# Expert weights in a ring of four: gate and up loaded after an expert's first products, down after its second

## The diff under test

`load_expert` is cut into `load_up` (gate and up) and `load_down`. For experts 4 to 15, SyncE now issues gate and up of expert n+1 when the first products of the expert four ahead of it in the ring's order (n-3) are done, and after that down of expert n when the second products of expert n-4 are done; then it waits for all of expert n to land, as before.

```diff
 def load_expert(sp, a, m, n):
+    load_up(sp, a, m, n)
+    load_down(sp, a, m, n)
+
+
+def load_up(sp, a, m, n):
...
     sp.dma_start(up[:, :, 0:FF], wg_d[e, :, :, :]).then_inc(m.expert_in[r], 16)
     sp.dma_start(up[:, :, FF:2 * FF], wu_d[e, :, :, :]).then_inc(m.expert_in[r], 16)
+
+
+def load_down(sp, a, m, n):
...
     sp.dma_start(down, wd_d[e, :, :, :]).then_inc(m.expert_in[r], 16)
...
             landed(RING - 1)
+            def last_place(n):
+                return sp.value_load(m.cum[0:1, n - RING:n - RING + 1], min_val=0, max_val=SLOTS)
+
+            def next_up(n):
+
+                sp.wait_ge(up_done, last_place(n))
+                load_up(sp, a, m, n)
+
+            def next_down(n):
+
+                sp.wait_ge(tile_done, last_place(n) + 1)
+                load_down(sp, a, m, n)
+                landed(n)
+            next_up(RING)
             for n in range(RING, NE):
-                done = sp.value_load(m.cum[0:1, n - RING:n - RING + 1], min_val=0, max_val=SLOTS)
-                sp.wait_ge(tile_done, done + 1)
-                load_expert(sp, a, m, n)
-                landed(n)
+                if n + 1 < NE:
+                    next_up(n + 1)
+                next_down(n)
```

More of the change, by code:

```diff
@@ L175, in load_expert @@
 def load_expert(sp, a, m, n):
+    load_up(sp, a, m, n)
+    load_down(sp, a, m, n)
+def load_up(sp, a, m, n):
     e, r = n % NG * EG + n // NG, n % RING
     up = m.ring[:, r * UP:r * UP + UP].rearrange("p (k f) -> p k f", k=KD)
-    down = m.ring[:, RING * UP + r * DOWN:RING * UP + r * DOWN + DOWN].rearrange("p (f n) -> p f n", f=FC)
     wg_d = a.w_gate[0, :, :, :].rearrange("e (k p) f -> e p k f", p=128)
     wu_d = a.w_up[0, :, :, :].rearrange("e (k p) f -> e p k f", p=128)
-    wd_d = a.w_down[0, :, :, :].rearrange("e (k p) n -> e p k n", p=128)
     sp.dma_start(up[:, :, 0:FF], wg_d[e, :, :, :]).then_inc(m.expert_in[r], 16)
     sp.dma_start(up[:, :, FF:2 * FF], wu_d[e, :, :, :]).then_inc(m.expert_in[r], 16)
+def load_down(sp, a, m, n):
+    e, r = n % NG * EG + n // NG, n % RING
+    down = m.ring[:, RING * UP + r * DOWN:RING * UP + r * DOWN + DOWN].rearrange("p (f n) -> p f n", f=FC)
+    wd_d = a.w_down[0, :, :, :].rearrange("e (k p) n -> e p k n", p=128)
     sp.dma_start(down, wd_d[e, :, :, :]).then_inc(m.expert_in[r], 16)
```

## The computation

```python
# xn (tokens, 1024); w_gate, w_up (16, 1024, 256); w_down (16, 256, 1024); all float32
h = silu(einsum("btd,edf->btef", xn, w_gate)) * einsum("btd,edf->btef", xn, w_up)
h = h * gates[..., None]              # nonzero for two experts of each token
return einsum("btef,efd->btd", h, w_down)
```

## Baseline

| | |
|---|---|
| runs | 1344.59 us median, 1341.58 to 1351.52 |
| profiled execution | 1346.16 us, span 1344.2 us |
| TensorE (PE) busy | 1117.5 us, 83% of the span |
| VectorE, ScalarE, GpSimd busy | 572.7, 460.5, 302.1 us |
| up products, line 2335 | 400 records, 183.9 us, 614 ns each |
| down products, line 2367 | 200 records, 90.2 us, 594 ns each |
| DMA moved | 210.55 MB, mean 157 GB/s |
| granted TensorE clock | 0.915 of full, mean |

### Profiler output for the unedited kernel

One profiled execution on the slowest core, in us unless ns is written; L12 is line 12 of the kernel. 1 busy time (PEld: TensorE's weight loads), 2 busy tenths in 40 slices (PEclk: granted clock), 3 DMA queues, 4 the chain that ended last, 5 costly groups with the idle time before them and its releaser, 6 DMA issues. The chain is left out here.

```text
span 1344.2 us, 24209 instructions
## 1 busy us (share of the span) xinstructions
PE 1117.5 (83%) x9100; PEld 834.5 (62%) x9100; DVE 572.7 (43%) x1023; ACT 460.5 (34%) x885; POOL 302.1 (22%) x323
## 2 busy tenths in 40 slices
PE   6989998798999999167776877799929989998885
PEld 6989997577787878045554555588715434443342
DVE  5412011454445554678887874422272212223220
ACT  8011100554444444466767574321200101111111
POOL 4300000000000000322333220532011332335543
PEclk9999999699998999578888789899959989999998
DMA  6321111202121030699898992963415698888311
GB/s 200 97 63 48 49 33 31 82 34 97 48 81 63 17 113 18 223 320 326 298 340 291 350 305 80 323 239 126 169 48 182 167 288 262 247 254 248 59 26 21
DMA packets 165871, 210.55 MB, mean 157 GB/s; under 512 B 24029, under 2 KB 112606, under 8 KB 165762
## 3 DMA queue, kind: packets, MB, share of 16 engines
q1 hardware_dynamic: 144514, 168.70, 38.1%
q0 software_dynamic: 18176, 34.29, 9.8%
q10 hardware_dynamic: 3072, 6.03, 1.2%
HBM read 179.68 MB, written 60.82 MB: 179 GB/s over the span
## 5 line engine op out<-in xcount | busy, mean ns | idle before, releaser
L2335 PE MATMUL ps<-ring,e_xgT 128*128 x400 | 183.9, 614 | 21.0 <-issue 15.0
L2335 PEld LDWEIGHTS ps<-ring,e_xgT 128*128 128x128 f32 x400 | 76.8, 197 | 113.1 <-issue 113.1
L640 PE MATMUL ps<-xh,a_wh 128*128 128x384 f32 (+1 forms) x288 | 100.9, 350 | 6.1 <-ACT a_ro L799 3.3
L640 PE MATMUL ps<-xl,a_wh 128*128 128x384 f32 (+1 forms) x288 | 97.0, 337 | 0.0
L640 PE MATMUL ps<-xh,a_wl 128*128 128x384 f32 (+1 forms) x288 | 96.8, 336 | 0.0
L2367 PE MATMUL ps<-ring,e_hT 128*128 x200 | 90.2, 594 | 3.4 <-DVE e_oE L2448 1.7
L2405 ACT ACTIVATE e_sg<-ps 128x256 f32<-128x256 f32 x32 | 12.2, 382 | 232.7 <-PE ps L2335 232.7
L2292 POOL DMA_INDIRECT out_y_prompt<-e_oE,slot_to x32 | 50.5, 1578 | 163.3 <-issue 133.2
L2441 DVE TENSOR_TENSOR e_hid<-e_sg,ps 128x256 f32<-128x256 f32 x32 | 13.4, 419 | 169.9 <-ACT e_sg L2405 169.9
L1186 POOL TENSOR_TENSOR h_X<-h_X,h_q 128x256 f32<-128x256 f32 (+1 forms) x56 | 44.8, 812 | 175.0 <-ACT h_X L1454 123.6
L354 PE MATMUL ps<-p_wvh,xh 128*128 128x256 f32 (+1 forms) x288 | 81.6, 283 | 0.4 <-POOL xl L308 0.4
(11 more groups left out here) (380 smaller groups left out, 2465.8 us busy)
## 6 DMA issues: line engine op xcount, KB each, us to landing
d_K<-in_cache_k SPq DMA_DIRECT2D x128, 256.0 KB, 4.1
d_V<-in_cache_v SPq DMA_DIRECT2D x128, 256.0 KB, 5.7
ring<-in_w_gate SPq DMA_DIRECT2D x16, 1024.0 KB, 6.9
ring<-in_w_up SPq DMA_DIRECT2D x16, 1024.0 KB, 10.6
ring<-in_w_down SPq DMA_DIRECT2D x16, 1024.0 KB, 12.9
zT<-a_zs POOLq DMA_DIRECT2D x12, 544.0 KB, 3.0
a_w<-in_w_in SPq DMA_DIRECT2D x12, 512.0 KB, 3.8
n_xb<-in_x_prompt SPq DMA_DIRECT2D x8, 512.0 KB, 5.9
```

Source lines behind the costliest of these rows:

```text
L640: ins = pe.matmul(m.ps[:, 7, 0:w0], left[:, n, k, :], right[:, k, c0:c0 + w0], start=(k == 0 and j == 0), stop=(k == KD - 1 and j == 2))
L2335: ins = pe.matmul(m.ps[:, 2 + u, :], xgT[:, u, k, :], up_k[:, bass.ds(r * KD + k, 1), :].squeeze(1), start=(k == 0), stop=(k == KD - 1))
```

## On the chip

The edit hardly moved the run time (-0.47%).

The changed kernel takes 1341.12 us, the median of 19 runs, beside 1346.34 us, the median of 19, for the kernel before: a ratio of 0.9953 with a 95% interval of 0.9935 to 0.997, that is 6.3 us less (0.0047 of 1346.34; the interval gives 4.0 to 8.8). One execution of 4908.77 us is left out of the ratio, though not out of the median; the others lie between 1333.38 and 1345.01 us. The two medians by themselves are 5.2 us apart.

A forecast was written before the change was run, and what follows sets the result against it. TensorE was taken to set the pace in the expert stage. Removing 6.0 us of weight waits and 2.1 us of slow clock gives 8.1 us, plus 0.3 us where the next products start cold: 1336.5 us, range 1330 to 1345.

The forecast's parts named there:

- TensorE sets the pace: Expert stage: one tile costs TensorE 11.4 us, back to back; weights take only its waits on SyncE's semaphore, 6.0 us.
- The unexplained idle time before up products: TensorE's idle time before up products that no releaser explains: 15.0 us, forecast to stay.
- the chain of three loads: Recycled-ring loads issued at 1074.3, 1087.0, 1104.0 us; first gate and up could start about 1047, next pair about 1060.
- Landings of these three loads: Forecast near 1079, 1092, 1106 us, against 1085.3, 1102.2, 1116.7 before; TensorE wants them at 1085, 1097, 1109.
- So the waits should go: TensorE's two waits for weights in the expert stage, 6.0 us together, were forecast to vanish through earlier landings.
- the 6.0 us: TensorE's two waits for SyncE before the change: 5.3 us at the ninth tile, 0.7 us one tile on.
- the way to a slower kernel: SyncE issues in order: a busy expert delays down by 11.4 us per tile; about 1360 us; slower by over 1%: 0.05.
- 2.1 us of slow clock behind the long wait: Ninth tile's up products after its 5.3 us wait: 9.17 us instead of 7.03 at a lower clock; forecast saved.
- 8.1 us in sum: Forecast saving in the expert stage: 6.0 us of waiting plus 2.1 us of slow clock behind the long wait.

## Looking back

### Why the prediction was right, and where one step of it missed

The main cause: with gate and up loaded as soon as the first products of the expert four back are done, the weights of the ninth tile land before TensorE wants them. That took away a wait of 5.3 us and 2.1 us of slow products behind it, less 1.4 us by which another wait grew, 5.9 us in the traces. The kernel takes 6.3 us less (ratio 0.9953, 0.9935 to 0.997). With the early start alone, and no load issued ahead of an expert's landing, it took 1339.53 us (ratio 0.9936) and no tile lost time to weights; with the issue ahead alone and the old wait it took 1417.62 us (ratio 1.052).

- *TensorE sets the pace, and weights cost only what stands against SyncE's semaphore, and the slow clock behind it.* Held. With the loads of experts 4 to 15 left out, the stage from its first up product to the end took 324.0 us, beside 324.8 us for the change and 333.0 us before. The unexplained idle time before up products (15.0 us before) stayed at 14.5 us without any of these loads.
- *In the chain of three loads, those of experts 5, 6 and 7, the first pair of gate and up starts 26 us earlier and the next at about 49 us after the stage begins.* Held: the pair that the prediction put 36 us behind the first up product went out after 34.7 us, and the next, put at 49 us, after 49.3 us.
- *Landings of these three loads near 1079, 1092 and 1106 us.* The stage began 5.9 us later in the new trace; less that, they landed at 1077.1, 1091.4 and 1109.4 us. Two held. The third was late. Its last 1 MB, the down weights of expert 7, went out at 1095.1 us on the same count, so a landing at 1106 gave it 10.9 us; it took 14.2 us, because 2 MB for the next expert had been issued 3 us before it.
- *So the waits should go.* This is the step that failed, by that third landing. TensorE came for those weights at 1107.4 us, a little before the forecast 1109; with a landing at 1106 there would still have been no wait, and with 1109.4 there was one of 2.2 us, so 2.2 of the 6.0 us stayed. The forecast named this order, the next expert's pair ahead of this expert's down weights, as the way to a slower kernel, but priced it only as a wait of SyncE for a busy expert and not as a queue of bytes. With the two issues exchanged, the same transfer landed after 7.4 us, and the wait was gone. The Trainium skill, DMA: Bandwidth & Descriptors, section Queues, rings and completion order, says that each DMA engine takes the descriptors of a ring in their order; 14.2 against 7.4 us agrees.
- *2.1 us of slow clock behind the long wait.* Held: the ninth tile's up products take 7.03 us where they took 9.17.
- *8.1 us in sum, 1336.5 us.* Measured: 6.3 us (4.0 to 8.8) and 1341.12 us. Of the 4.6 us between the two times, 1.75 us is the kernel before, whose median is 1346.34 us over its 19 runs and was 1344.59 over the first 3; 2.2 us is the wait that stayed; the rest is below what the runs resolve.
- *The way to about 1360 us, down weights held back by an expert of three or more tiles.* It was not put to the test. With the two issues exchanged, the down weights of experts 4 to 15 went out right after the second products of tiles 1, 3, 4, 5, 6, 7, 8, 10, 11, 13, 14 and 16 (counted from 0), so none of the experts 0 to 11, for which these loads wait, has more than two tiles in this routing. What a late release can cost shows with the stricter wait for second products: 62.1 us of waits for weights.

### What to carry to other kernels

Release each part of a ring's slot at the last reader of that part: two thirds of these weights were free two tiles before the rest, and that alone was enough to close a 5 us hole. When an in-order issuer takes on two streams of transfers, put the one that is needed first ahead in the queue, and count what is issued just before a transfer into its time; the same 1 MB took 7.4 or 14.2 us here by that order. Where the work ahead of the changed stage varies by more than the effect, compare traces from a fixed event of the stage: the first up product of the expert stage fell between 1006.0 and 1017.1 us in these traces.

### What the runs showed of the hardware

The clock took different turns after waits of similar length. The windows of the kernel before (us, then its length, busy us and count of each engine, then PEclk, the granted clock, DMA share and GB/s), around the 5.3 us wait of the ninth tile:

```profile
1097.20:1102.40 5.20, 0.00 (x0) 0.00 (x0) 1.26 (x2) 0.00 (x0) 3.91 (x3) 0.74 1.01 281
1102.40:1106.50 4.10, 4.09 (x5) 1.85 (x6) 0.00 (x0) 0.00 (x0) 0.30 (x1) 0.50 0.83 193
1106.50:1111.60 5.10, 5.10 (x14) 2.23 (x13) 0.00 (x0) 0.00 (x0) 0.00 (x0) 1.00 1.09 369
```

The clock fell within the wait, was 0.50 (1.2 GHz) for the first 4.1 us of products and 1.00 (2.4 GHz) after that. The same view of the kernel after: first the remaining wait and its products, then two of the late idle times with theirs:

```profile
1113.30:1115.40 2.10, 0.00 (x0) 0.00 (x0) 1.29 (x2) 0.00 (x0) 1.38 (x1) 1.00 0.06 16
1115.40:1122.60 7.20, 7.15 (x18) 3.28 (x19) 0.00 (x0) 0.00 (x0) 2.82 (x3) 1.00 0.92 219
1236.20:1239.10 2.90, 0.16 (x2) 0.00 (x0) 2.90 (x6) 0.96 (x2) 1.91 (x2) 1.00 0.16 17
1239.10:1247.90 8.80, 8.78 (x17) 3.85 (x18) 0.55 (x1) 0.00 (x0) 6.51 (x5) 0.81 0.60 118
1252.50:1255.30 2.80, 0.00 (x0) 0.00 (x0) 2.80 (x6) 0.96 (x2) 1.99 (x2) 1.00 0.17 16
1255.30:1262.40 7.10, 7.09 (x17) 3.27 (x18) 0.47 (x1) 0.00 (x0) 5.88 (x5) 1.00 0.15 19
```

The 2.2 us wait cost no clock. Of two idle times, of 2.77 and 2.84 us, one did and one did not: the products behind the first ran at a mean clock of 0.81 and took 8.82 us, those behind the second ran at 1.00 and took 7.13. Two such slow groups, of 8.82 or 8.83 us, fell in the profiled executions before, after and with the stricter wait for second products, three in each of the kernels with the early start alone, with the two issues exchanged and without the loads. Each is 1.7 us. They do not need the transfers, as the kernel without the loads has them too. Whether their number is scatter between executions or follows from the weight waits earlier in the stage is not shown: there is one trace for each kernel, and the three with a wait for weights have two groups, the three without have three.
